# Convolution outputs first and gate pairs as seven block products in the merge of a tuned two-block kernel

## The chip, the cores and the metric

The kernel runs on one core of one Trainium2 chip. The metric is the device time of one execution in microseconds; less is better. The kernel before takes 2105.28 us, the median of three runs (2104.55 to 2105.44).

## What is computed

Two transformer-like blocks on 512 tokens of width 1024, in fp32. The change lies in the merge of the first block, where the gated attention output and the gated convolution output are projected, each is weighted by a sigmoid gate, and the sum is mixed:

```python
def merge_branches(o, g, cb, cc, ch, ga, gb, rows, g_head, w_gla_out, w_conv, w_conv_out, w_mix_out):
    ...
    y_gla = (o * jax.nn.silu(g)) @ w_gla_out
    u = cc * ch
    ...
    y_conv = (cb * uc) @ w_conv_out
    merged = jax.nn.sigmoid(ga) * y_gla + jax.nn.sigmoid(gb) * y_conv
    return merged @ w_mix_out
...
    x = x + gt1[:, None, :] * mix_l
    x = x + gt2[:, None, :] * swiglu(modulate(rmsnorm(x, g_ffn[l]), sh2, sc2), w_ffn_in[l], w_ffn_out[l])
```

Here `ga` and `gb` are two 1024-wide parts of `h @ w_in`, with `h` the modulated, normed input. The shifts, scales and gates (`sh1` to `gt2`) are parts of `silu(c) @ w_ada + b_ada`.

## The kernel before

All tiles are transposed: 128 partitions hold 128 of the 1024 features, `KC` = 8 tiles make a tensor, and the 512 tokens lie along the free axis. Each fp32 product is made of three fp32r products: weights and activations are split into a high and a low part, and for each of the 8 input tiles `products` (L721) issues low × high, high × low and high × high. A **unit** is 128 output features for all tokens: 24 matmuls of 512 columns into one PSUM bank (`pe_unit`, L728).

Weights come one unit at a time, 512 KB, into one of four **slots**. SP starts the load (`sp_unit`, L372) as soon as the low part of the slot's former unit is made. ScalarE copies the high part (`act_hi`, L1560), GpSimd subtracts it from the raw weights and leaves the low part (`pool_lo`, L518), and TensorE runs the unit. Each engine has its own program, written out by hand, and runs it strictly in order; semaphores tie them together. A new load into a slot thus needs the two copies of the former unit, and a new high part needs the former unit's end on TensorE.

The merge (`pe_merge`, `act_merge`, `dve_merge`, `sp_merge`) makes eight rounds, one for each tile of output features. A round is four units in the order slot 1 (gate a, input `h1`), slot 0 (gated output `og`), slot 3 (gate b, `h1`), slot 2 (convolution output `y`), each in the PSUM bank of its number. In round 0 the gate units run ahead of the merge, and then y and og. ScalarE takes the sigmoids out of PSUM, and VectorE multiplies, adds and splits the result (`mg_hi`, `mg_lo`).

VectorE also does the modulation for the second half of the block in here: 32 loads of 512 KB of `w_ada`, into two buffers `ada_w`, four in a round, each followed by one multiply-and-sum on VectorE (L2484). SP starts load number a only when sum a − 2 has read the buffer (`sp_ada`, L419), and load 1 waits for a Silu on ScalarE (L1796) that makes the vector they are multiplied with. The loads stand in SP's queue between the weight loads.

Behind the merge come eight mixing units (`pe_mix`) with `mg_hi` and `mg_lo` as input, with a residual read into `x_res`, and then the first feed-forward. In it, most pairs of hidden units are already done as **blocked forms**: two units for two token halves are a 2 × 2 block matrix product that takes seven block products of sums instead of eight (L1174 to L1176, matmuls of 256 columns). A form there has two sets of weight slots in turn, so that the sums of one are made while the other runs.

The lines that a reader needs besides these: `merge(r)` of `dve_merge` (L2461 on), the gated output's split in `act_gated` (L1766 to L1784), which ends just as the merge begins, and the loop of ScalarE in `act_merge` (L1786 on).

## Time and profile before

| | before |
|---|---|
| median of three runs | 2105.28 us |
| the profiled execution | 2104.85 us |
| its span, from the first to the last instruction | 2103.1 us |
| TensorE busy | 2077.8 us, 99% |
| VectorE busy | 1516.8 us, 72% |
| ScalarE busy | 1007.8 us, 48% |
| GpSimd busy | 782.1 us, 37% |

The times in rows of the trace are microseconds from the span's start. The merge proper begins at 403.68 and the mixing units at 570.1. TensorE's busy share counts matmuls whose records overlap by their pipeline, so the distance from one start to the next is what a matmul costs in a gapless stretch. A wait stands in brackets behind the instruction that ended it, with the engine and line that released it.

### The profile page before, as it was taken

Reading aid. Unit: us, or ns where it says so; the run is one execution under the profiler, and the core shown is the slowest. Engines: PE = TensorE matmul, PEld = TensorE weight load, DVE = VectorE, ACT = ScalarE, POOL = GpSimd, SP = SyncE. Lnnn points to the kernel's source line nnn. Section 1 sums busy time; section 2 is a strip of 40 time slices with the busy share of each in tenths; the row PEclk is TensorE's granted clock in tenths of the full one; section 3 lists DMA queues with packets and bytes.
Section 4 is the critical chain, followed back from the end, with each engine's and each line's share of the span. In section 5 each row is a group of like instructions: output and inputs, shape, how many; then the busy total and the mean of one; then the engine's idle time right before and its main releaser. Section 6 shows DMA issues by size and latency. Waiting matters only on the chain.

```text
span 2103.1 us, 33500 instructions
## 1 busy us (share of the span) xinstructions
PE 2077.8 (99%) x12587; PEld 1800.2 (86%) x12587; DVE 1516.8 (72%) x2318; ACT 1007.8 (48%) x1672; POOL 782.1 (37%) x482
## 2 busy tenths in 40 slices
PE   8999999999999999999999999999999999999997
PEld 6888888788888999998878999998888878999996
DVE  4317655733459877768977989886788877898985
ACT  3415655733344444445564444445666754444433
POOL 2333444344431343334754233333333334233332
PEclk9999999999999999999999999999999999999999
DMA  8221222266542332332133232322222123233231
GB/s 318 81 63 58 81 80 79 62 224 205 175 146 95 96 111 91 114 106 91 46 101 101 85 107 91 118 94 91 81 81 80 57 72 112 71 109 103 91 121 51
DMA packets 60117, 217.49 MB, mean 103 GB/s; under 512 B 6736, under 2 KB 7888, under 8 KB 58832
## 3 DMA queue, kind: packets, MB, share of 16 engines
q1 hardware_dynamic: 59984, 215.68, 31.6%
q8 instruction: 88, 1.44, 0.3%
q14 instruction: 45, 0.37, 0.1%
HBM read 213.55 MB, written 2.10 MB: 103 GB/s over the span
## 4 chain that ended last, share of the span: by engine, by line
PE 90%; DVE 6%; ACT 2%; issue 2%; POOL 0%; DVEq 0%; ACTq 0%; POOLq 0%
PE ps L724 13%; PE ps L725 13%; PE ps L726 13%; PE ps L1176 8%; PE ps L1175 8%; PE ps L1174 8%; PE ps L1189 5%; PE ps L1190 5%; PE ps L1191 5%; PE ps L954 1%; PE ps L953 1%; PE ps L955 1%; PE ps L1426 1%; PE ps L1062 1%; DVE y_lo L2445 1%
## 5 line engine op out<-in xcount | busy, mean ns | idle before, releaser
L518 POOL TENSOR_TENSOR w_lo<-w_raw,w_hi 128x1024 fp32r<-128x1024 f32 (+1 forms) x183 | 438.5, 2417 | 587.4 <-ACT w_hi L1560 582.3
L724 PE MATMUL ps<-h_hi,w_lo 128*128 128x512 f32 x1008 | 399.3, 396 | 3.2 <-DVE h_lo L2204 1.6
L725 PE MATMUL ps<-h_lo,w_hi 128*128 128x512 f32 x1008 | 392.9, 390 | 0.0
L726 PE MATMUL ps<-h_hi,w_hi 128*128 128x512 f32 x1008 | 392.9, 390 | 0.0
L1560 ACT ACTIVATE w_hi<-w_raw 128x1024 fp32r<-128x1024 f32 (+1 forms) x190 | 192.4, 1038 | 166.7 <-PE ps L726 94.6
L1174 PE MATMUL ps<-ht_hi,w_lo 128*128 128x256 f32 x816 | 231.0, 283 | 0.2 <-DVE x L2505 0.2
L1175 PE MATMUL ps<-ht_lo,w_hi 128*128 128x256 f32 x816 | 230.9, 283 | 0.0
L1176 PE MATMUL ps<-ht_hi,w_hi 128*128 128x256 f32 x816 | 230.9, 283 | 0.0
L724 PEld LDWEIGHTS ps<-h_hi,w_lo 128*128 128x128 f32 x1008 | 189.3, 188 | 45.8 <-issue 4.7
L726 PEld LDWEIGHTS ps<-h_hi,w_hi 128*128 128x128 f32 x1008 | 189.2, 188 | 40.5
L725 PEld LDWEIGHTS ps<-h_lo,w_hi 128*128 128x128 f32 x1008 | 189.4, 188 | 36.9 <-issue 1.0
L569 POOL TENSOR_TENSOR w_lo<-w_raw,w_hi 128x512 fp32r<-128x512 f32 x51 | 66.0, 1294 | 352.1 <-ACT p_five L1972 306.7
L1189 PE MATMUL ps<-gu_hi,out_lo 128*128 128x512 f32 x456 | 178.7, 392 | 0.0
L1190 PE MATMUL ps<-gu_lo,out_hi 128*128 128x512 f32 x456 | 178.6, 392 | 0.0
L1191 PE MATMUL ps<-gu_hi,out_hi 128*128 128x512 f32 x456 | 177.4, 389 | 0.0
L1176 PE MATMUL ps<-h_hi,w_hi 128*128 128x256 f32 x612 | 173.2, 283 | 0.0
L1175 PE MATMUL ps<-h_lo,w_hi 128*128 128x256 f32 x612 | 173.1, 283 | 0.0
L1174 PE MATMUL ps<-h_hi,w_lo 128*128 128x256 f32 x612 | 172.7, 282 | 0.4 <-DVE ps L2779 0.4
L1174 PEld LDWEIGHTS ps<-ht_hi,w_lo 128*128 128x128 f32 x816 | 156.7, 192 | 0.3 <-issue 0.3
L1175 PEld LDWEIGHTS ps<-ht_lo,w_hi 128*128 128x128 f32 x816 | 156.7, 192 | 0.0
L1176 PEld LDWEIGHTS ps<-ht_hi,w_hi 128*128 128x128 f32 x816 | 156.7, 192 | 0.0
L2504 DVE TENSOR_TENSOR x<-ps,x 128x512 f32<-128x512 f32 x176 | 119.9, 683 | 21.6 <-PE ps L1191 13.3
(492 smaller groups left out, 4662.0 us busy)
## 6 DMA issues: line engine op xcount, KB each, us to landing
w_raw<-in_w_ffn_in SPq DMA_DIRECT2D x132, 512.0 KB, 3.7
out_raw<-in_w_ffn_out SPq DMA_DIRECT2D x57, 512.0 KB, 5.7
w_raw<-in_w_hg SPq DMA_DIRECT2D x40, 512.0 KB, 4.0
w_raw<-in_w_conv_gate SPq DMA_DIRECT2D x32, 512.0 KB, 3.8
w_raw<-in_w_merge SPq DMA_DIRECT2D x32, 512.0 KB, 4.7
ada_w<-in_w_ada SPq DMA_DIRECT2D x32, 512.0 KB, 4.8
w_raw<-in_w_cp SPq DMA_DIRECT2D x20, 512.0 KB, 3.9
w_raw<-in_w_qkv SPq DMA_DIRECT2D x16, 512.0 KB, 4.2
```

Of the source, the lines that this page charges most:

```text
L518: pool.tensor_tensor(w_lo[s][:, 0:n], raw[s][:, 0:n], w_hi[s][:, 0:n].bitcast(F32), ALU.subtract).then_inc(lo_done[s], 1)
L724: pe.matmul(out, wl, hi, start=first, stop=False)
L725: pe.matmul(out, wh, lo, start=False, stop=False)
L726: return pe.matmul(out, wh, hi, start=False, stop=last)
L1174: pe.matmul(out, f_lo[p][f][:, w], hi, start=(k == 0 and not add), stop=False, skip_group_check=add)
L1175: pe.matmul(out, f_hi[p][f][:, w], lo, start=False, stop=False, skip_group_check=add)
L1176: mm = pe.matmul(out, f_hi[p][f][:, w], hi, start=False, stop=(k == HK - 1), skip_group_check=add)
L1189: pe.matmul(ps[:, bank, :], lo[:, w], gu_hi[:, g, :], start=(first and t == 0), stop=False)
L1190: pe.matmul(ps[:, bank, :], hi[:, w], gu_lo[:, g, :], start=False, stop=False)
L1191: mm = pe.matmul(ps[:, bank, :], hi[:, w], gu_hi[:, g, :], start=False, stop=(last and t == 1))
L1560: act.activation(w_hi[s][:, 0:n], raw[s][:, 0:n], ACT.Copy).then_inc(hi_done[s], 1)
L2504: return dve.tensor_tensor(x[:, n, :], ps[:, bank, :], source[:, n, :], ALU.add)
```

## The change

The order of the merge is new. All eight convolution outputs are computed first, in slots 2 and 0 in turn and banks 1 and 0, and ScalarE copies each to SBUF (`y_out`). Then comes the first gated output. Then come seven **forms**, r = 1 to 7, one for each remaining pair of gate units (gate a and gate b of tile r; those of tile 0 still run ahead of the merge). A form takes the pair as a 2 × 2 block product: four terms of 12 matmuls with 256 columns into banks 2, 3, 6 and 7, then the whole gated output of tile r (24 matmuls with 512 columns, slots 2 and 0 in turn), then three more terms that add onto the first banks. Seven terms are 84 matmuls instead of 48 of twice the columns.

The terms need sums of the four blocks of `h1` (`terms_sum` and `terms_low` on VectorE, with ScalarE's copies in between, once) and sums of the weight blocks of slots 1 and 3 (`weight_sums`, `sum_2_low`, `sums_3_4`, once for each form). There is one set of weight slots for gates, 1 and 3. The modulation sums stand in another order: two between the two batches of term sums, sixteen (`ADA_EARLY` = 18) ahead of the first gate product and `terms_low`, and two in each form. The eight mixing units use the slots in the order 2, 1, 3, 0, 2, 1, 0, 3, and the residual load waits for slot 3's last gate unit instead of slot 2's last unit.

The core of the diff (ScalarE's copies of weight halves, semaphore bases of later stages and the host's packing of weights are left out):

```diff
+G11, G12, G21, G22 = 2, 3, 6, 7
+MERGE_FORMS = KC - 1
+SIDES = (2, 0)
+ADA_EARLY = 18
+MIX_SLOTS = (2, 1, 3, 0, 2, 1, 0, 3)
+MIX_BANKS = (1, 2, 3, 0, 1, 2, 0, 3)
...
+            def unit(s, q):
+                sp_unit(sp, s, q, dram["w_merge"][q - Q_MERGE, s])
+
+            def ada(first, last):
+                for a in range(first, last):
+                    if a >= 2:
+                        sp.wait_ge(S["ada2_used"], a - 1)
+                    sp.dma_start(ada_w[a % 2][:, :], dram["w_ada"][a]).then_inc(S[f"ada_full{a % 2}"], 16)
+
+            for s in range(4):
+                unit(s, Q_MERGE)
+            for s in (2, 0, 1, 3):
+                unit(s, Q_MERGE + 1)
             sp.wait_ge(S["side_val"], 2 * KC)
             sp.dma_start(ada_w[1][:, :], dram["conditions"][0:1].broadcast_to([P, D])).then_inc(S["small_in"], 16)
-            sp.dma_start(ada_w[0][:, :], dram["w_ada"][0]).then_inc(S["ada_full0"], 16)
+            ada(0, 1)
             sp.wait_ge(S["cond_ready"], 3)
-            sp.dma_start(ada_w[1][:, :], dram["w_ada"][1]).then_inc(S["ada_full1"], 16)
-            with sp.Fori(0, 6) as r:
-                for half in range(2):
-                    for s in (2 * half, 2 * half + 1):
-                        sp_unit(sp, s, r + (Q_MERGE + 2), dram["w_merge"][bass.ds(r + 2, 1), s].squeeze(0))
-                    for i in range(2):
-                        sp_ada(sp, 4 * r + (2 * half + 2 + i), i)
...
-            sp.wait_ge(unit_done[2], Q_MERGE + 8)
+            ada(1, 2)
+            for j in range(4, KC + 2):
+                unit(side_slot(j), side_q(j))
+                ada(3 * j - 10, 3 * j - 7)
+            for r in range(1, KC):
+                if r + 1 < KC:
+                    unit(side_slot(r + 1), side_q(KC + r + 1))
+                    unit(1, Q_MERGE + r + 1)
+                    unit(3, Q_MERGE + r + 1)
+                    ada(ADA_EARLY + 2 * r, ADA_EARLY + 2 * r + 2)
+            for q in range(2):
+                for s in MIX_SLOTS[0:4]:
+                    sp_unit(sp, s, Q_MIX + q, dram["w_mix"][q, s])
+            sp.wait_ge(unit_done[3], Q_MERGE + KC)
             sp.dma_start(x_res[:, :, :], dram["x"]).then_inc(S["small_in"], 16)
...
+        def pool_merge(pool):
+            def side(j):
+                pool_lo(pool, side_slot(j), side_q(j))
+
+            def first_lows(r):
+
+                i = r - 1
+                pool.wait_ge(S["form_high"], 4 * i + 1)
+                pool.tensor_tensor(gf_lo[0], g_11, gf_hi[0].bitcast(F32), ALU.subtract).then_inc(S["side_lo"], 1)
+                pool.wait_ge(S["form_high"], 4 * i + 2)
+                pool.tensor_tensor(gf_lo[3], g_21, gf_hi[3].bitcast(F32), ALU.subtract).then_inc(S["side_lo"], 1)
+
+            side(2)
+            side(3)
+            first_lows(1)
+            for j in range(4, KC + 2):
+                side(j)
+            for r in range(1, KC):
+                i, q = r - 1, Q_MERGE + r
+                pool.wait_ge(S["form_sum"], 5 * i + 5)
+                pool.wait_ge(hi_done[1], q + 1)
+                pool.tensor_tensor(gf_lo[0], g_12, gf_hi[0].bitcast(F32), ALU.subtract).then_inc(lo_done[1], 1)
+                pool.wait_ge(hi_done[3], q + 1)
+                pool.tensor_tensor(gf_lo[2], g_22, gf_hi[2].bitcast(F32), ALU.subtract).then_inc(lo_done[3], 1)
+                if r + 1 < KC:
+                    side(KC + r + 1)
+                    first_lows(r + 1)
...
+            def form(r):
+
+                i, q = r - 1, Q_MERGE + r
+                pe.wait_ge(S["sig_a"], r)
+                pe.wait_ge(S["side_lo"], 1 + 2 * i + 1)
+                term(0, G11, block(0, 0)).then_inc(S["side_mm"], 1)
+                if r == 1:
+                    pe.wait_ge(S["sig_b"], 1)
+                    pe.wait_ge(S["side_val"], 2 * KC + 14)
+                pe.wait_ge(S["form_sum"], 5 * i + 3)
+                term(1, G12, summed(T2)).then_inc(S["side_mm"], 1)
+                if r == 1:
+                    pe.wait_ge(S["side_val"], 2 * KC + 16)
+                else:
+                    pe.wait_ge(S["merged"], 2 * r - 1)
+                pe.wait_ge(S["form_sum"], 5 * i + 4)
+                term(2, G21, summed(T3)).then_inc(S["side_mm"], 1)
+                pe.wait_ge(S["side_lo"], 1 + 2 * i + 2)
+                term(3, G22, summed(T1)).then_inc(S["side_mm"], 1)
+                gated(r, 0, KC)
+                pe.wait_ge(S["form_kept"], 3 * i + 1)
+                pe.wait_ge(lo_done[1], q + 1)
+                term(0, G11, block(1, 0), add=True)
+                pe.wait_ge(S["joined"], 5 * i + 2)
+                pe.wait_ge(S["joined"], 5 * i + 4)
+                term(1, G12, block(1, 1), add=True).then_inc(unit_done[1], 1)
+                pe.wait_ge(lo_done[3], q + 1)
+                pe.wait_ge(S["joined"], 5 * i + 5)
+                term(2, G21, summed(T4), add=True).then_inc(unit_done[3], 1)
+
+            for j in range(KC):
+                y_unit(j)
+            gated(0, 0, KC)
+            for r in range(1, KC):
+                form(r)
...
+            for j in range(KC):
+                act.wait_ge(unit_done[side_slot(j)], side_q(j) + 1)
+                if j == 4:
+                    act.wait_ge(S["side_val"], 2 * KC + 12)
+                act.activation(y_out[j][:, :], ps[:, side_bank(j), :], ACT.Copy).then_inc(S["y_read"], 1)
+                side(j + 2)
+                if j == 0:
+                    act.wait_ge(S["split_lo"], 3 * KC)
+                    act.wait_ge(S["small_in"], 32)
+                    act.activation(cond2, ada_w[1][:, :], ACT.Silu).then_inc(S["cond_ready"], 1)
+                if j == 1:
+                    first_high(1)
+                if j == 2:
+                    sums_1_2(1)
+                    sum_3(1)
...
+                    side(KC + r + 1)
+                else:
+                    act_hi(act, MIX_SLOTS[0], Q_MIX)
+                act.wait_ge(unit_done[1], q + 1)
                 act.wait_ge(S["merge_a"], r)
-                act.wait_ge(unit_done[1], q + 1)
-                act.activation(sig_a[:, :], ps[:, 1, :], ACT.Sigmoid).then_inc(S["sig_a"], 1)
-                act_hi(act, 1, q + 1)
-                act_hi(act, 0, q + 1)
-                act.wait_ge(S["merge_b"], r)
+                act.activation(sig_a[:, :].rearrange("p (a n) -> p a n", a=2), ps[:, G11:G12 + 1, 0:HT], ACT.Sigmoid)\
+                   .then_inc(S["sig_a"], 1)
+                if r + 1 < KC:
+                    first_high(r + 1)
+                    sums_1_2(r + 1)
+                else:
+                    act_hi(act, MIX_SLOTS[1], Q_MIX)
                 act.wait_ge(unit_done[3], q + 1)
-                act.activation(sig_b[:, :], ps[:, 3, :], ACT.Sigmoid).then_inc(S["sig_b"], 1)
-                act_hi(act, 3, q + 1)
-                act_hi(act, 2, q + 1)
-                high(r)
+                act.activation(ps[:, G21:G22 + 1, 0:HT], ps[:, G21:G22 + 1, 0:HT], ACT.Sigmoid).then_inc(S["sig_b"], 1)
+                if r + 1 < KC:
+                    sum_3(r + 1)
...
+            def weight_sums(r):
+
+                i = r - 1
+                for s in (1, 3):
+                    dve.wait_ge(raw_full[s], 16 * (Q_MERGE + r) + 16)
+                dve.tensor_tensor(g_x[0][:, :], g_11, g_21, ALU.subtract)
+                dve.tensor_tensor(g_21, g_21, g_22, ALU.add).then_inc(S["form_sum"], 1)
+                dve.wait_ge(S["form_sum"], 5 * i + 1)
+                dve.tensor_tensor(g_x[1][:, :], g_21, g_11, ALU.subtract).then_inc(S["form_sum"], 1)
+
+            def sum_2_low(r):
+
+                dve.wait_ge(S["form_high"], 4 * (r - 1) + 3)
+                dve.tensor_tensor(gf_lo[1], g_x[1][:, :], gf_hi[1].bitcast(F32), ALU.subtract).then_inc(S["form_sum"], 1)
+
+            def sums_3_4(r):
+
+                i = r - 1
+                dve.wait_ge(S["form_high"], 4 * i + 4)
+                dve.tensor_tensor(gf_lo[2], g_x[0][:, :], gf_hi[2].bitcast(F32), ALU.subtract).then_inc(S["form_sum"], 1)
+                dve.wait_ge(S["form_sum"], 5 * i + 4)
+                dve.tensor_tensor(g_x[0][:, :], g_12, g_x[1][:, :], ALU.subtract).then_inc(S["form_sum"], 1)
...
+            terms_sum(0)
+            ada(0, 2)
+            terms_sum(1)
+            weight_sums(1)
+            sum_2_low(1)
+            sums_3_4(1)
+            ada(2, ADA_EARLY)
+            merge_b(0)
+            terms_low()
+            for r in range(1, KC):
+                merge(r - 1)
+                form(r)
+                ada(ADA_EARLY + 2 * (r - 1), ADA_EARLY + 2 * r)
+                if r + 1 < KC:
+                    weight_sums(r + 1)
+                    sum_2_low(r + 1)
+                merge_b(r)
+                if r + 1 < KC:
+                    sums_3_4(r + 1)
+            merge(KC - 1)
+            merge_low(KC - 1)
```

Three places where the instructions stand in another order.

**ScalarE, from the last gated output to the start of the merge.** Before (`w_hi_53` to `w_hi_56` are slots 0 to 3, `og_hi_165` the last gated tile, `ada_w_179` holds the conditions):

```order
L1560 ACTIVATE w_hi_56<-w_raw_52 128x1024 [waits unit_done3,raw_full3]
L1766 ACTIVATE ps<-g_sb 128x512 [waits split_lo]
L1772 ACTIVATE og_hi_163<-ps 128x512 [waits side_val]
L1766 ACTIVATE ps<-g_sb 128x512 [waits split_lo]
L1772 ACTIVATE og_hi_164<-ps 128x512 [waits side_val]
L1772 ACTIVATE og_hi_165<-ps 128x512 [waits side_val]
L1782 ACT_TABLE_LOAD
L1782 ACTIVATE sig_a<-ps 128x512 [waits unit_done1]
L1784 ACTIVATE sig_b<-ps 128x512 [waits unit_done3]
L1560 ACTIVATE w_hi_53<-w_raw_49 128x1024 [waits unit_done0,raw_full0,split_lo]
L1560 ACTIVATE w_hi_55<-w_raw_51 128x1024 [waits unit_done2,raw_full2]
L1796 ACT_TABLE_LOAD
```

After:

```order
L1903 ACTIVATE og_hi_164<-ps 128x512 [waits side_val]
L1903 ACTIVATE og_hi_165<-ps 128x512 [waits side_val]
L1909 ACT_TABLE_LOAD
L1909 ACTIVATE sig_a<-ps 128x512 [waits unit_done1]
L1911 ACTIVATE sig_b<-ps 128x512 [waits unit_done3]
L1947 ACTIVATE y_out_183<-ps 128x512 [waits unit_done2]
L1691 ACTIVATE w_hi_55<-w_raw_51 128x1024 [waits unit_done2,raw_full2]
L1952 ACT_TABLE_LOAD [waits small_in]
L1952 ACTIVATE ps<-ada_w_179 128x1024 [waits split_lo]
L1947 ACTIVATE y_out_184<-ps 128x512 [waits unit_done0]
L1691 ACTIVATE w_hi_53<-w_raw_49 128x1024 [waits unit_done0,raw_full0]
L1922 ACTIVATE w_hi_54<-w_raw_50 128x512 [waits unit_done1,raw_full1]
```

Behind the sigmoids now stands the copy of the first convolution output, and then the weights of slot 2 for the third unit. The copies of the gates' slots 1 and 3 for round 1, of which the first row before shows one, are gone from among the gated outputs; slot 1's comes as a half (128x512) behind the second convolution output.

**SP, the first modulation loads.** Before (`w_raw_49` to `w_raw_52` are the raw weights of slots 0 to 3; the loop's rows):

```order
L372 ISA [waits lo_done0]
L372 DMA w_raw_49<-in_w_merge 128x1024
L372 ISA [waits lo_done1]
L372 DMA w_raw_50<-in_w_merge 128x1024
L418 ISA
L419 ISA [waits ada2_used]
L419 DMA ada_w_178<-in_w_ada 128x1024
L419 ISA [waits ada2_used]
L419 DMA ada_w_179<-in_w_ada 128x1024
```

After, from the second modulation load on:

```order
L454 DMA ada_w_179<-in_w_ada 128x1024 [waits cond_ready]
L402 DMA w_raw_51<-in_w_merge 128x1024 [waits lo_done2]
L454 DMA ada_w_178<-in_w_ada 128x1024 [waits ada2_used]
L454 DMA ada_w_179<-in_w_ada 128x1024 [waits ada2_used]
L454 DMA ada_w_178<-in_w_ada 128x1024 [waits ada2_used]
L402 DMA w_raw_49<-in_w_merge 128x1024 [waits lo_done0]
L454 DMA ada_w_179<-in_w_ada 128x1024 [waits ada2_used]
L454 DMA ada_w_178<-in_w_ada 128x1024 [waits ada2_used]
L454 DMA ada_w_179<-in_w_ada 128x1024 [waits ada2_used]
L402 DMA w_raw_51<-in_w_merge 128x1024 [waits lo_done2]
```

Before, two weight loads and two modulation loads alternate. After, one weight load stands between three modulation loads, each of which waits for a sum on VectorE.

**GpSimd, the gate weights from form to form.** Before, the loop over rounds subtracts whole slots 0, 1, 2, 3 in turn:

```order
L518 TENSOR_TENSOR w_lo_57<-w_raw_49,w_hi_53 128x1024 [waits unit_done0,hi_done0]
L518 TENSOR_TENSOR w_lo_58<-w_raw_50,w_hi_54 128x1024 [waits unit_done1,hi_done1]
L518 TENSOR_TENSOR w_lo_59<-w_raw_51,w_hi_55 128x1024 [waits unit_done2,hi_done2]
L518 TENSOR_TENSOR w_lo_60<-w_raw_52,w_hi_56 128x1024 [waits unit_done3,hi_done3]
L522 REGISTER_ALU
L522 COMPARE_AND_BRANCH
```

After, the end of the convolution outputs, the first form's second half and the second form's first half (rows with 128x512 are halves of slots 1 and 3, of one and the same set):

```order
L550 TENSOR_TENSOR w_lo_57<-w_raw_49,w_hi_53 128x1024 [waits unit_done0,hi_done0]
L550 TENSOR_TENSOR w_lo_59<-w_raw_51,w_hi_55 128x1024 [waits unit_done2,hi_done2]
L550 TENSOR_TENSOR w_lo_57<-w_raw_49,w_hi_53 128x1024 [waits unit_done0,hi_done0]
L699 TENSOR_TENSOR w_lo_58<-w_raw_50,w_hi_54 128x512 [waits hi_done1,form_sum]
L701 TENSOR_TENSOR w_lo_60<-w_raw_52,w_hi_56 128x512 [waits hi_done3]
L550 TENSOR_TENSOR w_lo_59<-w_raw_51,w_hi_55 128x1024 [waits unit_done2,hi_done2]
L686 TENSOR_TENSOR w_lo_58<-w_raw_50,w_hi_54 128x512 [waits form_high]
L688 TENSOR_TENSOR w_lo_58<-w_raw_52,w_hi_54 128x512 [waits form_high]
```

The two subtractions that wait on `form_high` make the first low parts of the next form, and stand behind the gated output's slot. `form_high` counts ScalarE's copies of halves, the first of which waits for the end of the former form's use of slot 1.

## Rows read from the trace of the kernel before

**Rows 1.** The page: TensorE's granted clock in 40 slices, and the chain that ended last.

```profile
PEclk9999999999999999999999999999999999999999
...
PE 90%; DVE 6%; ACT 2%; issue 2%; POOL 0%; DVEq 0%; ACTq 0%; POOLq 0%
```

**Rows 2.** Timeline of TensorE in the merge loop: start us, us, engine line operation.

```profile
445.02 0.39 PE L724 MATMUL ps<-og_hi,w_lo 128*128 128x512 f32 x1
...
466.79 0.39 PE L724 MATMUL ps<-og_hi,w_lo 128*128 128x512 f32 x1
```

**Rows 3.** The same in the first feed-forward: a blocked form's start, and the next output unit.

```profile
725.12 0.28 PE L1174 MATMUL ps<-h_hi,w_lo 128*128 128x256 f32 x1
...
730.88 0.40 PE L1189 MATMUL ps<-gu_hi,out_lo 128*128 128x512 f32 x1
```

**Rows 4.** Busy time by windows: window, length, busy time of each engine, clock, DMA.

```profile
680.00:860.00 180.00, 179.40 (x1244) 167.77 (x1243) 143.75 (x215) 77.76 (x139) 66.26 (x64) 1.00 0.31 100
```

**Rows 5.** Timeline of TensorE at the merge's opening; in brackets idle time and releaser.

```profile
403.68 0.48 PE L724 MATMUL ps<-y_hi,w_lo 128*128 128x512 f32 x1
...
417.70 0.49 PE L724 MATMUL ps<-h_hi,w_lo 128*128 128x512 f32 x1 [0.30 <-ACT sig_a L1782]
```

**Rows 6.** Timeline of ScalarE there: sigmoid a, two weight copies, the Silu.

```profile
416.96 0.60 ACT L1782 ACTIVATE sig_a<-ps 128x512 f32<-128x512 f32 x1
...
417.93 2.01 ACT L1560 ACTIVATE w_hi<-w_raw 128x1024 fp32r<-128x1024 f32 x2
...
421.25 1.03 ACT L1796 ACTIVATE ps<-ada_w 128x1024 f32<-128x1024 f32 x1
```

**Rows 7.** The page, costliest groups: GpSimd's weight subtractions, busy us and mean ns.

```profile
L518 POOL TENSOR_TENSOR w_lo<-w_raw,w_hi 128x1024 fp32r<-128x1024 f32 (+1 forms) x183 | 438.5, 2417 | 587.4 <-ACT w_hi L1560 582.3
```

**Rows 8.** Timeline of VectorE in the merge: modulation sums, each the reader of one load.

```profile
426.02 1.22 DVE L2484 CUSTOM_DVE_ANT_0 ada_w<-ada_w,ps 128x1024 f32<-128x1024 f32 x1 [1.36 <-DMA ada_w<-in_w_ada]
...
442.84 1.21 DVE L2484 CUSTOM_DVE_ANT_0 ada_w<-ada_w,ps 128x1024 f32<-128x1024 f32 x1
...
443.98 1.22 DVE L2484 CUSTOM_DVE_ANT_0 ada_w<-ada_w,ps 128x1024 f32<-128x1024 f32 x1
...
447.90 1.22 DVE L2484 CUSTOM_DVE_ANT_0 ada_w<-ada_w,ps 128x1024 f32<-128x1024 f32 x1 [2.69 <-DMA ada_w<-in_w_ada]
...
449.94 1.22 DVE L2484 CUSTOM_DVE_ANT_0 ada_w<-ada_w,ps 128x1024 f32<-128x1024 f32 x1 [0.81 <-DMA ada_w<-in_w_ada]
...
573.41 1.21 DVE L2484 CUSTOM_DVE_ANT_0 ada_w<-ada_w,ps 128x1024 f32<-128x1024 f32 x1
...
574.54 1.22 DVE L2484 CUSTOM_DVE_ANT_0 ada_w<-ada_w,ps 128x1024 f32<-128x1024 f32 x1
...
578.23 1.22 DVE L2484 CUSTOM_DVE_ANT_0 ada_w<-ada_w,ps 128x1024 f32<-128x1024 f32 x1 [2.47 <-DMA ada_w<-in_w_ada]
...
580.99 1.22 DVE L2484 CUSTOM_DVE_ANT_0 ada_w<-ada_w,ps 128x1024 f32<-128x1024 f32 x1 [1.53 <-DMA ada_w<-in_w_ada]
```

**Rows 9.** Timeline of VectorE at the feed-forward's terms: first of six sums, low parts.

```profile
657.64 1.22 DVE L2643 TENSOR_TENSOR h_up<-h_hi,h_lo 128x1024 f32<-128x1024 f32 x1
...
662.44 2.44 DVE L2663 TENSOR_TENSOR ht_lo<-h_sum,ht_hi 128x1024 fp32r<-128x1024 f32 x2
```

**Rows 10.** Timelines of ScalarE and GpSimd: first high part of a form, its low part.

```profile
668.47 0.62 ACT L1894 ACTIVATE w_hi<-w_raw 128x512 fp32r<-128x512 f32 x1
...
669.16 1.29 POOL L534 TENSOR_TENSOR w_lo<-w_raw,w_hi 128x512 fp32r<-128x512 f32 x1 [49.72 <-ACT w_hi L1894]
```

**Rows 11.** Timelines of VectorE and GpSimd in the mixing units.

```profile
590.95 0.75 DVE L2498 SCALAR_TENSOR_TENSOR hs_lo<-x,amp,hs_hi 128x512 fp32r<-128x512 f32 x1 [0.80 <-ACT hs_hi L1820]
...
610.51 2.06 DVE L2498 SCALAR_TENSOR_TENSOR hs_lo<-x,amp,hs_hi 128x512 fp32r<-128x512 f32 x1 [0.79 <-ACT hs_hi L1820]
...
609.62 2.40 POOL L518 TENSOR_TENSOR w_lo<-w_raw,w_hi 128x1024 fp32r<-128x1024 f32 x1 [1.71 <-ACT w_hi L1560]
```

**Rows 12.** Timeline of VectorE: its first residual operation in the mixing units.

```profile
589.41 0.75 DVE L2505 SCALAR_TENSOR_TENSOR x<-ps,mod,x_res 128x512 f32<-128x512 f32 x1 [6.17 <-DMA x_res<-in_x]
```

315 lines of the change are left out of this document (214 added, 101 removed).

## Prediction

> **What bounds the kernel now.** I read the chain of work that ended last first. TensorE has 90% of it [rows 1], and the slices show its granted clock at 9, which is 90% of full speed or more, in all 40. So only two things change the time here: fewer or cheaper matmuls, and gaps in TensorE's stream. I then read TensorE's timeline in the merge loop. The matmul that begins a round with the gated output starts at 445.02, and the one that begins the next round at 466.79 [rows 2]. That is 21.77 us for four units of 24 matmuls with 512 columns, or 0.2268 us per matmul and 5.44 per unit, with no gap. In the first feed-forward, the blocked form that the change copies starts at 725.12 and the output matmul after its 48 matmuls of 256 columns starts at 730.88 [rows 3]: 0.120 each. That stage is fed nearly always, 179.40 us busy of 180 [rows 4], but it has two sets of weight buffers. Last I read the opening of the merge on each engine, because there the change reorders most.
>
> **1. Matmuls removed.** Seven gate pairs cost 48 matmuls of 0.2268 each before (10.88) and 84 of 0.120 after (10.08). The saving is 0.80 a pair, **5.6 us** in all. All other units keep their number and shape.
>
> **2. Old waits removed.** Before, the first two units (48 matmuls, 10.88 us) lie between 403.68 and 417.70 [rows 5], 14.02 us, because the gated output is still being split. After, the second unit is a convolution output whose input and weights are there. The saving is **3.1 us**. With these two and no new wait, the profiled run of 2104.85 would become 2096.1.
>
> **3. The third unit's weights.** After 403.68, two units run gapless to 414.6. The third takes slot 2 again. ScalarE copies its high half only after the last gated output, a table load, the two sigmoids from 416.96 on, and a new copy of the first result. Before, ScalarE was free for the next weights at 417.93 [rows 6]. The new copy is as long as a sigmoid: (417.93 − 416.96) / 2 = 0.49. The weight copy takes 1.0 (2.01 for two) and GpSimd's subtraction 2.42 [rows 7]. So the unit starts at 417.93 + 0.49 + 1.0 + 2.42 + 0.1 for hand-overs, about 422.0, a wait of 7.4 us.
>
> **4. The modulation loads in front of the first form.** This is the largest term. Behind VectorE's ops for the terms and weights stand 16 modulation sums (numbers 2 to 17), then one gate product, and only then the low parts without which the form's second block can't run. Before, the sums of a round had the whole round of 21.8 us, four at a time.
> When do they begin? The Silu that releases load 1 ends at 422.3 [rows 6], and before, sum 1 then began at 426.02 [rows 8]. It ends at 427.2. Six ops of the second terms batch take 662.44 − 657.64 = 4.8 [rows 9], to 432.0. Three weight sums, two low parts and one more difference, each half of a 1.22 us op [rows 9], take some 0.65 each (3.9), and between them ScalarE makes two high copies at 0.62 [rows 10]. That gives 436.5 without a collision. One more thing can lie in the way: the op at 610.51 takes 2.06 while GpSimd subtracts from 609.62 to 612.02 and ends just after it, against 0.75 for the same line at 590.95 [rows 11]. The new ops with two SBUF inputs run beside GpSimd's subtractions, so I take one such delay, 1.5, and 438 as the start.
> How fast do they go? There are two buffers, and a load waits until the sum before last has read its buffer. From a sum to the next one in the same buffer I read 442.84 to 447.90 (5.06), 443.98 to 449.94 (5.96), 573.41 to 578.23 (4.82) and 574.54 to 580.99 (6.45) [rows 8], with other weight loads in the queue, as there will be after. The mean is 5.57 per pair of sums. Seven steps of a pair from sum 2 lead to sum 16: 438 + 39.0 = 477.0. Sum 17 follows 449.94 − 447.90 = 2.04 later and takes 1.22. Then come the gate product (0.6) and two low parts (2.44, rows 9). The form's second block starts at 483.4 with 0.1 for the hand-over. Gapless it would start at 403.68 + 9 × 5.44 + 12 × 0.12 = 454.1. So **29.3 us** are lost, and part 3 lies within them. So does the wait of the fifth unit: GpSimd has its weights queued behind the second low part of the first form, which waits for a weight sum on VectorE (432.0 + 2 × 0.65 = 433.3); it starts at 433.3 + 0.62 + 1.29 + 2.42 + 0.2 = 437.8. So do the waits of units six to nine: each of their raw loads is queued on SP behind three modulation loads.
> Bounds: loops of 4.82 and a start at 436.5 give 22.6; loops of 6.45 and a start at 439 give 36.5.
>
> **5. The form's third block** needs the other two low parts: 2.44 − 1.44 of the second block's own time, **1.0 us**.
>
> **6. Hand-over between forms, six times.** There is one set of gate weights. From the end of the sixth product of a form, ScalarE takes the sigmoid (0.49) and copies the next high part (0.62), and GpSimd subtracts (1.29) [rows 10]. With some 0.4 for semaphores this is 2.8. The seventh product covers 12 × 0.12 = 1.44 of it. So TensorE waits 1.4 us, **8.4 us** in all. Before, a form of the feed-forward has the other set ready, which is why that stage shows hardly any wait [rows 4]; that is no evidence for one set. The next block's low part is made in the shadow of these steps and of the first block's 1.44; if GpSimd delays it as in rows 11, 1 us more is lost at each, 6 in all. The bounds are 1.0 and 2.4 per hand-over, 6 to 14.
>
> **7. Costed at nothing.** The copies of the convolution results replace nothing on the path: ScalarE waits for TensorE there. The last mixed result's low part is hidden behind 2 × 21 matmuls (9.5 us) of the mixing units that don't use it. The residual load is released by the end of the last gate unit, which comes just ahead of the mixing units as before; before, VectorE waits 6.17 for it [rows 12] and TensorE goes on in other banks. If that cover is too short, a microsecond or two is lost. The mixing units' slots follow the order in which they come free. The feed-forward and all behind it are only shifted.
>
> **Sum:** −5.6 − 3.1 + 29.3 + 1.0 + 8.4 = +30.0. On the profiled run that is 2134.9. The median of the runs is 2105.28, 0.4 above it, so I forecast **2135**. By the bounds of parts 4 and 6: 2104.85 − 8.7 + 22.6 + 1 + 6 + 0.4 = 2126, and 2104.85 − 8.7 + 36.5 + 1 + 14 + 0.4 = 2148. As these ends hardly come together, the case's own range is 2126 to 2144.
>
> A page bears on part 4. The Trainium skill, "SBUF — State Buffer", section "Who interferes with whom", says that a VectorE instruction with two SBUF inputs and a GpSimd instruction exclude each other, and whichever starts second waits for the other's end. By that rule the trace agrees in rows 11. Taken for every new op with two SBUF inputs, it would put several GpSimd ops of 2.4 or 1.29 in the way, and the sum would come out 3 to 6 us higher.
>
> **Rivals.**
> *The loads run ahead (about 2121).* The gaps between sums could be due to SP's order in the old loop and not to the load's own length. If a pair takes 3.6 us or less (two thirds of a unit, since three sums come with each unit), the chain of sums is hidden. What is left: the third unit's 7.4, the fifth's start at about 437.8 (4.9 late), and the sixth, whose raw load stands behind a load that waits for sum 2: 439.2 + 0.5 for the issues + 3.7 for the load (422.3 to 426.02) + 1.0 + 2.42 + 0.3 = 447.1 instead of 443.3 (3.8). That is 16.1, and 2104.85 − 8.7 + 16.1 + 8.4 + 0.4 = 2121. For it: after a sum, the next in the other buffer can come 2.04 later. Against it: no pair in rows 8 is under 4.8.
> *The other side (about 2096): not slower.* If every copy and load were ready as in the feed-forward, only parts 1 and 2 would be left: 2096.1 + 0.4. This decides where the third unit's weights are split by 414.6, pairs of sums come within 3.6 and a hand-over takes no more than 1.44. For it speaks rows 4. Against it, each of the three conditions is missed in a row: 417.93 before the copies even begin, 4.8, and 2.8.
> *TensorE's clock falls (about 2153).* The trace of before shows the full clock all through, but also no gap of several microseconds in the merge. After the waits of parts 3 and 4 the matmuls may come at the 1.2 GHz level, that is at twice the interval. If all of the units from the third to the gated output ran so, they would take 422 + 7 × 10.88 = 498.2, and the second block would start at 501 instead of 483.4: +17.6. If only part of each unit does, it is absorbed, because two units are paced by six sums, that is three pairs of 5.57, or 8.4 us a unit.
> The Trainium skill, "TensorE: Matmul & The Clock Gate", "Part 1: The HAM clock gate", says that the slow level is the default and activity lifts it; that is the reason for this rival, and no row of before tests it.
>
> **How the numbers follow.** The sum above has 0.70, the hidden loads 0.12, the clock 0.12, the other side 0.06. The range 2118 to 2152 takes in the first two cases, and of the clock's case the milder half; it leaves out the other side, the worst of the clock, and the tails. About 0.2% (4 us) is what a measurement of this kernel can tell from no change. Half of the other side's 0.06 would be within it: faster 0.03, same 0.03, slower 0.94.
>
> **What would show it.** In the new trace: convolution unit three should start near 422, the first form's second block near 483, with VectorE's wait on modulation loads in front of its low parts; forms should follow each other in about 10.08 + 5.44 + 1.4 = 16.9 us, with TensorE's wait put down to GpSimd's low part. If the second block starts near 470 the loads run ahead; if the granted clock there is about half, the third rival holds; if forms follow in 15.5, part 6 is wrong. Most likely to be wrong is part 4's loop, at 7 us for each microsecond of it.

## The result and the profile after

The changed kernel takes 2140.06 us, the median of six runs (2139.35 to 2146.93), against 2105.28 before. The ratio is 1.0172, with a 95% interval of 1.0157 to 1.0187. So it is slower, by 34.8 us in the medians, which is under 2% but clear of the noise; the forecast was 2135, with 2118 to 2152 as the range. The profiled execution took 2139.65 us, with a span of 2137.9.

The page of the changed kernel shows TensorE at 97% instead of 99%, and a smaller share for it in the chain that ended last (before, [rows 1]):

```profile
PE 2082.3 (97%) x12839; PEld 1813.3 (85%) x12839; DVE 1580.8 (74%) x2411; ACT 1025.0 (48%) x1727; POOL 787.9 (37%) x496
...
PE 86%; DVE 7%; ACT 3%; issue 2%; DMA 2%; POOL 0%; DVEq 0%; ACTq 0%; SPq 0%
```

Two rows tell in which stage the loss lies. Before, the first convolution unit starts at 403.68 [rows 5] and the first mixing matmul at 570.14, 166.46 us for the merge (TensorE):

```profile
570.14 0.39 PE L724 MATMUL ps<-mg_hi,w_lo 128*128 128x512 f32 x1
```

After, they start at 404.22 and 605.01, 200.79 us. What follows is as long as before: 2137.9 − 605.01 = 1532.9 after, 2103.1 − 570.14 = 1533.0 before. So 34.3 us of the loss lie in the merge; the other 0.5 lies ahead of it (last section).

TensorE's timeline there (start us, us, engine line operation; in brackets the idle time before it and what ended it): the first convolution unit, the third one, the next matmul of that, the second and third block of the first form, its gated output, the first block of the second and of the third form, the first mixing unit.

```profile
404.22 0.48 PE L785 MATMUL ps<-y_hi,w_lo 128*128 128x512 f32 x1
...
422.73 0.77 PE L785 MATMUL ps<-y_hi,w_lo 128*128 128x512 f32 x1 [7.37 <-POOL w_lo L550]
423.29 0.63 PE L786 MATMUL ps<-y_lo,w_hi 128*128 128x512 f32 x1
...
487.12 0.55 PE L1189 MATMUL ps<-h1t_hi,w_lo 128*128 128x256 f32 x1 [5.01 <-issue]
...
490.43 0.39 PE L1189 MATMUL ps<-h1t_hi,w_lo 128*128 128x256 f32 x1 [0.40 <-DVE h1t_lo L2694]
...
493.40 0.40 PE L785 MATMUL ps<-og_hi,w_lo 128*128 128x512 f32 x1
...
504.54 0.36 PE L1189 MATMUL ps<-h_hi,w_lo 128*128 128x256 f32 x1 [1.21 <-POOL w_lo L686]
...
521.51 0.36 PE L1189 MATMUL ps<-h_hi,w_lo 128*128 128x256 f32 x1 [1.21 <-POOL w_lo L686]
...
605.01 0.40 PE L785 MATMUL ps<-mg_hi,w_lo 128*128 128x512 f32 x1
```

TensorE's waits in the merge (for what, us in total, times, longest):

```profile
PE ps L785 <- POOL w_lo L550: 19.9, 6, 7.4
PE ps L1189 <- POOL w_lo L686: 7.2, 6, 1.2
PE ps L1189 <- issue: 5.0, 1, 5.0
PE ps L1189 <- DVE h1t_lo L2694: 0.4, 1, 0.4
```

The third unit starts at 422.7 after 7.37 us of waiting. The first form's second block starts at 487.1; the profile puts that wait down to "issue", and VectorE's timeline tells what it was: one op of the first terms batch, a weight sum's low part, sums number 2, 16 and 17, the gate product, and the four low parts.

```profile
420.30 2.83 DVE L2685 TENSOR_TENSOR h_sum<-h_down,h_sum 128x512 f32<-128x512 f32 x1
...
435.99 2.84 DVE L2718 TENSOR_TENSOR w_lo<-g_x,w_hi 128x512 fp32r<-128x512 f32 x1
...
439.48 1.21 DVE L2663 CUSTOM_DVE_ANT_0 ada_w<-ada_w,ps 128x1024 f32<-128x1024 f32 x1
...
479.55 1.22 DVE L2663 CUSTOM_DVE_ANT_0 ada_w<-ada_w,ps 128x1024 f32<-128x1024 f32 x1 [2.12 <-DMA ada_w<-in_w_ada]
...
482.03 1.22 DVE L2663 CUSTOM_DVE_ANT_0 ada_w<-ada_w,ps 128x1024 f32<-128x1024 f32 x1 [1.25 <-DMA ada_w<-in_w_ada]
...
483.18 1.57 DVE L2730 TENSOR_TENSOR mrg_b<-sig_b,y_out 128x512 f32<-128x512 f32 x1
484.68 5.70 DVE L2694 TENSOR_TENSOR h1t_lo<-h_sum,h1t_hi 128x1024 fp32r<-128x1024 f32 x4
```

Sum 17 ends at 483.2, and TensorE goes on as soon as two low parts are there. The same loads held ScalarE too: its copies of the terms' high parts, which the low parts need, begin at 481.67, behind the copy of the tenth unit's weights, whose load stands behind modulation loads in SP's queue.

```profile
480.71 1.06 ACT L1691 ACTIVATE w_hi<-w_raw 128x1024 fp32r<-128x1024 f32 x1 [6.00 <-DMA w_raw<-in_w_merge]
```

Then the forms follow each other at 521.51 − 504.54 = 16.97 us.

### The profile page after: what moved, and what is told of

The parts are those of the page before. It is cut to its first block, busy times and chain, and to the rows that moved or that the text cites. A ratio compares the mean times of both kernels' runs of the same rounds, so it can differ in the third digit from the quotient of the medians.

```text
span 2137.9 us, 33971 instructions
## 1 busy us (share of the span) xinstructions
PE 2082.3 (97%) x12839; PEld 1813.3 (85%) x12839; DVE 1580.8 (74%) x2411; ACT 1025.0 (48%) x1727; POOL 787.9 (37%) x496
## 4 chain that ended last, share of the span: by engine, by line
PE 86%; DVE 7%; ACT 3%; issue 2%; DMA 2%; POOL 0%; DVEq 0%; ACTq 0%; SPq 0%
PE ps L785 11%; PE ps L786 11%; PE ps L787 11%; PE ps L1307 8%; PE ps L1306 8%; PE ps L1305 8%; PE ps L1320 5%; PE ps L1321 5%; PE ps L1322 5%; DMA ada_w<-in_w_ada 2%; PE ps L1014 1%; PE ps L1015 1%; PE ps L1016 1%; PE ps L1189 1%; PE ps L1191 1%
## 5 line engine op out<-in xcount | busy, mean ns | idle before, releaser
L550 POOL TENSOR_TENSOR w_lo<-w_raw,w_hi 128x1024 fp32r<-128x1024 f32 (+1 forms) x169 | 405.5, 2418 | 553.1 <-ACT w_hi L1691 548.1
L785 PE MATMUL ps<-h_hi,w_lo 128*128 128x512 f32 x896 | 355.9, 397 | 2.1 <-DVE h_lo L2398 0.8
L786 PE MATMUL ps<-h_lo,w_hi 128*128 128x512 f32 x896 | 349.6, 390 | 0.0
L787 PE MATMUL ps<-h_hi,w_hi 128*128 128x512 f32 x896 | 349.5, 390 | 0.0
L1691 ACT ACTIVATE w_hi<-w_raw 128x1024 fp32r<-128x1024 f32 (+1 forms) x176 | 177.7, 1036 | 144.2 <-PE ps L1016 56.1
L785 PEld LDWEIGHTS ps<-h_hi,w_lo 128*128 128x128 f32 x896 | 168.4, 188 | 40.2 <-issue 4.0
L787 PEld LDWEIGHTS ps<-h_hi,w_hi 128*128 128x128 f32 x896 | 168.4, 188 | 35.9
L786 PEld LDWEIGHTS ps<-h_lo,w_hi 128*128 128x128 f32 x896 | 168.6, 188 | 32.8 <-issue 1.0
```

Of the source, the lines that this page charges most:

```text
L550: pool.tensor_tensor(w_lo[s][:, 0:n], raw[s][:, 0:n], w_hi[s][:, 0:n].bitcast(F32), ALU.subtract).then_inc(lo_done[s], 1)
L785: pe.matmul(out, wl, hi, start=first, stop=False)
L786: pe.matmul(out, wh, lo, start=False, stop=False)
L787: return pe.matmul(out, wh, hi, start=False, stop=last)
L1691: act.activation(w_hi[s][:, 0:n], raw[s][:, 0:n], ACT.Copy).then_inc(hi_done[s], 1)
```

## The experiments

The first 180 us of the program differ by some 2 us between the profiled executions, in a stage that no edit touches (last section). So the table also gives the length of the merge in each of them, from the first convolution matmul to the first mixing matmul.

| kernel | median, us | first convolution to first mixing matmul, us |
|---|---|---|
| before | 2105.28 | 166.46 |
| changed | 2140.06 | 200.79 |
| 4 sums ahead of the low parts instead of 16 (e1) | 2120.46 | 179.48 |
| 10 sums ahead (e2) | 2126.07 | 186.76 |
| 20 sums ahead (e7) | 2154.22 | 212.42 |
| third unit's weights early (e3) | 2141.72 | 200.65 |
| gated output cut in two (e4) | 2131.84 | 191.62 |
| all together (e5) | 2103.44 | 162.28 |
| all together, uncut (e6) | 2109.00 | 168.30 |
| all together, sums spread further (e8) | 2105.61 | 166.13 |

My theory was the prediction's: the first form waits for a chain of modulation sums that is paced by two load buffers, the other waits of the opening lie inside that wait, and one set of gate weights costs 1.4 us at each of six hand-overs. The rivals were that slot refills and GpSimd cost the time and not the sums, and that the waits add up.

**e1, 4 sums ahead.** VectorE's order and SP's loads with other counts:

```diff
-ADA_EARLY = 18
+ADA_EARLY = 6
+ADA_FORMS = (4, 4, 4, 4, 4, 4, 2)
...
-                ada(3 * j - 10, 3 * j - 7)
+                ada(2 + ADA_EARLY * (j - 4) // 6, 2 + ADA_EARLY * (j - 3) // 6)
...
-                ada(ADA_EARLY + 2 * (r - 1), ADA_EARLY + 2 * r)
+                first = ADA_EARLY + sum(ADA_FORMS[0:r - 1])
+                ada(first, first + 2)
                 if r + 1 < KC:
                     weight_sums(r + 1)
+                ada(first + 2, first + ADA_FORMS[r - 1])
+                if r + 1 < KC:
                     sum_2_low(r + 1)
```

> Only 4 modulation sums (numbers 2 to 5) stand between the weight sums and the first form's low parts, instead of 16; forms 1 to 6 do four sums each and form 7 two. SP loads one instead of three modulation loads behind each of the six weight loads. Theory (the first form's second block waits for the chain of sums and the weight loads queued behind it): the second block moves from 487.1 to about 467 (fifth unit at 438.4, five units of 5.44 and one block of 1.44), so the kernel takes 2140.1 - 20 = about 2120. Rival 1 (the loss is in slot refills and GpSimd, not in the sums): under 5 us gained, 2135 to 2140. Rival 2 (the loads only move: twice as many sums in each form lengthen the forms): form period over 17 us, gain under 10.

Measured: 2120.46 us (2120.22 to 2120.79; 1.0068 of before, 1.0052 to 1.0085). TensorE's second block, and VectorE's last sum ahead of the low parts and the low parts themselves:

```profile
467.69 0.28 PE L1191 MATMUL ps<-h1t_hi,w_lo 128*128 128x256 f32 x1
...
449.87 1.22 DVE L2665 CUSTOM_DVE_ANT_0 ada_w<-ada_w,ps 128x1024 f32<-128x1024 f32 x1 [1.30 <-DMA ada_w<-in_w_ada]
...
463.54 6.00 DVE L2696 TENSOR_TENSOR h1t_lo<-h_sum,h1t_hi 128x1024 fp32r<-128x1024 f32 x4 [11.84 <-ACT h1t_hi L1963]
```

The second block is at 467.7. VectorE now waits 11.84 us for the high parts, that is for the end of the eighth convolution unit, where it had no wait before. The forms keep their 16.97 us with four sums each (483.71, 500.68 and 517.65 are their starts). The theory holds, and both rivals fall. The edit moves the sums on VectorE and the loads in SP's queue together, and TensorE's waits for weights in the units shrink with it, from 19.9 to 10.2 us; no run moves one without the other. Behind four sums the second block is still 467.69 − 404.70 − 50.43 = 12.6 us later than it would be without a gap; e5 takes most of that away.

**e2, 10 sums ahead.** As e1 with 12 and (3, 3, 3, 3, 3, 3, 2).

> A dose between: 10 sums (2 to 11) ahead of the low parts, forms with three sums each (the last with two), two modulation loads behind each weight load. Theory: three pairs fewer at 5.72 each put the second block at 487.1 - 17.2 = about 470, so about 2123. The step from 10 to 4 sums (e1) then gives only 3 us more, because the fifth unit's start at 438.4 and the units behind it become the bound. Rival 1: 2135 to 2140 again. A rival by which each sum costs the same all the way: 2123 here, but 2106 in e1.

Measured: 2126.07 us (2125.76 to 2126.56), 3 us above what I expected. The second block, the first and last sum, the low parts:

```profile
473.35 0.36 PE L1191 MATMUL ps<-h1t_hi,w_lo 128*128 128x256 f32 x1 [0.64 <-issue]
...
439.15 2.75 DVE L2722 TENSOR_TENSOR g_x<-w_raw,g_x 128x512 f32<-128x512 f32 x1
441.82 1.21 DVE L2665 CUSTOM_DVE_ANT_0 ada_w<-ada_w,ps 128x1024 f32<-128x1024 f32 x1
...
466.33 1.22 DVE L2665 CUSTOM_DVE_ANT_0 ada_w<-ada_w,ps 128x1024 f32<-128x1024 f32 x1 [1.97 <-DMA ada_w<-in_w_ada]
...
469.52 7.09 DVE L2696 TENSOR_TENSOR h1t_lo<-h_sum,h1t_hi 128x1024 fp32r<-128x1024 f32 x4 [1.15 <-ACT h1t_hi L1963]
```

From the first to the last sum there are nine steps in 24.5 us, 2.72 each, near the theory's 2.86. But the chain begins 2.1 us later than in the changed kernel (2.3, of which 0.2 is the merge's own later start), because the op at 439.15 takes 2.75 instead of 0.69; then the low parts wait 1.15 for ScalarE, and the four take 7.09 instead of 5.70. These ops have two inputs in SBUF and meet GpSimd's (last part of the next section).

**e7, 20 sums ahead.** As e1 with 22 and (2, 2, 2, 2, 2, 0, 0).

> The changed kernel with 20 instead of 16 sums ahead of the first form's low parts; the last two forms then have none. Theory (each sum ahead costs half a loop of two buffers, 2.86 us): 2140.1 + 4 x 2.86 = about 2151.5. Rival (the sums fit between other waits, and what was moved out of the last forms gives something back): under 2145.

Measured: 2154.22 us (2153.04 to 2156.09). The merge is 212.42 − 200.79 = 11.6 us longer, 2.9 us for each of the four sums; the theory gave 11.4. Of the other 2.5 us, 1.6 lie behind the merge: from the first mixing matmul on this execution took 1534.5 us instead of 1532.9, as those of e1 and e4 did, in stages that no edit touches. All three show a stretch of some 3 us there with a granted clock near half (0.51 from 1733.2 to 1736.4 in e7), and the changed kernel shows none.

So a sum ahead costs 2.9 us from 16 to 20, 2.3 from 10 to 16 (14.0 for six, with e2's collisions in it) and 1.2 from 4 to 10 (7.3 for six), where the units' own starts become the bound. The flattening is what the theory asked for; a rival with the same price all the way falls.

**e3, the third unit's weights early.** ScalarE copies them, and the first convolution result, among the gated outputs:

```diff
+                if j == 4:
+                    act_hi(act, side_slot(2), side_q(2))
                 if j + 2 < KC:
                     silu(j + 2)
+                if j == 5:
+                    act.wait_ge(unit_done[2], Q_MERGE + 1)
+                    act.activation(y_out[0][:, :], ps[:, side_bank(0), :], ACT.Copy).then_inc(S["y_read"], 1)
...
```

> ScalarE copies the third unit's weights and the first convolution result while it is still at the gated output, so the third unit starts at about 415.5 instead of 422.7. All else as in the changed kernel. Theory: the 7.4 us wait lies inside the wait for the chain of sums, so the time stays at 2139 to 2141. Rival (the waits of the units add up): 7 us gained, 2133.

Measured: 2141.72 us (2141.22 to 2144.88). TensorE's first, fourth and fifth unit with their waits, and the second block:

```profile
405.87 0.48 PE L785 MATMUL ps<-y_hi,w_lo 128*128 128x512 f32 x1
...
427.81 0.77 PE L785 MATMUL ps<-y_hi,w_lo 128*128 128x512 f32 x1 [5.08 <-POOL w_lo L550]
...
439.81 0.76 PE L785 MATMUL ps<-y_hi,w_lo 128*128 128x512 f32 x1 [4.54 <-POOL w_lo L550]
...
487.83 0.55 PE L1189 MATMUL ps<-h1t_hi,w_lo 128*128 128x256 f32 x1 [5.26 <-issue]
```

The third unit has no wait any more. The fourth and fifth wait instead, 5.08 and 4.54, and the second block comes 81.96 us after the first unit's start, against 82.90. The merge takes 200.65 us instead of 200.79; that the profiled execution is 1.5 us longer comes from the stage ahead, as the merge begins 1.65 us later. A wait of 7.4 us was taken away for nothing: it lay inside a longer one.

**e4, the gated output cut in two.**

```diff
-                gated(r, 0, KC)
+                gated(r, 0, KC // 2)
...
                 term(2, G21, summed(T4), add=True).then_inc(unit_done[3], 1)
+                gated(r, KC // 2, KC)
```

> The gated output's unit is cut in two: its first four input tiles stay between the first four and the last three block products, its last four follow the seventh block product. 12 matmuls (2.7 us) then lie between forms. Theory (the hand-over needs 2.9 us from the end of the sixth product, of which the seventh covers 1.44): forms follow every 15.5 us instead of 16.97, TensorE no longer waits at their start, and the kernel takes 2140.1 - 8.7 = about 2131.5. Rival (the joins on VectorE and the low parts then come too late for the sixth and seventh product, since only half a unit covers them): forms stay near 17 us, no gain or a loss.

Measured: 2131.84 us (2131.39 to 2131.99). TensorE has no gap over the forms (window, length, busy us and count of TensorE, its weight loads, VectorE, ScalarE and GpSimd, clock, DMA):

```profile
503.30:588.00 84.70, 84.70 (x589) 79.33 (x588) 65.21 (x108) 39.85 (x72) 43.58 (x28) 1.00 0.49 164
```

Forms now follow every 15.56 us, and the merge is 9.2 us shorter, 6 × 1.41 = 8.5 of it by the hand-overs. In the uncut kernel the step that TensorE waited for shows on ScalarE and GpSimd: the sigmoid right after the sixth product, the copy of the next high part, its low part.

```profile
501.94 0.60 ACT L1986 ACTIVATE sig_a<-ps 128x512 f32<-128x512 f32 x1 [5.71 <-PE ps L1191]
502.43 0.62 ACT L1922 ACTIVATE w_hi<-w_raw 128x512 fp32r<-128x512 f32 x1
...
503.13 1.27 POOL L686 TENSOR_TENSOR w_lo<-w_raw,w_hi 128x512 fp32r<-128x512 f32 x1 [5.72 <-ACT w_hi L1922]
```

From 501.94 to 503.13 + 1.27 = 504.40, and TensorE begins at 504.54. The chain is 2.6 us, and 2.9 from the start of the sixth product's last matmul, at 501.62.

**e5, all together.** e1 and e4, and: the third and fourth unit's weights and the first two results go ahead of the sigmoids, and the terms' high parts ahead of the tenth unit's weights; SP loads the fifth to ninth unit's weights ahead of loads 2 on; GpSimd takes the fifth to seventh unit's low parts ahead of the first form's; the sums 0 to 3 stand behind the weight sums and 4 and 5 behind the low parts.

```diff
-            side(2)
-            side(3)
+            for j in range(2, 7):
+                side(j)
             first_lows(1)
-            for j in range(4, KC + 2):
+            for j in range(7, KC + 2):
                 side(j)
...
-            ada(0, 2)
             terms_sum(1)
             weight_sums(1)
             sum_2_low(1)
             sums_3_4(1)
-            ada(2, ADA_EARLY)
+            ada(0, 4)
             merge_b(0)
             terms_low()
+            ada(4, ADA_EARLY)
```

> All waits named so far are taken away together: four modulation sums ahead of the low parts, two behind them, four in each of forms 1 to 6 and two in form 7; ScalarE splits the third and fourth units' weights ahead of the sigmoids; SP loads the weights of the fifth to ninth units ahead of the modulation loads 2 on; GpSimd splits the fifth to seventh units' weights ahead of the first form's; ScalarE makes the terms' high parts ahead of the tenth unit's weights; the gated output's unit is cut in two halves as in the run before. Theory (waits in series behind one another, each named by its engine): the second block starts at 455 to 457 instead of 487.1, the third follows it without the 2 us, forms follow every 15.5 us: 2140.1 - 31 - 2 - 8.7 = about 2098, 7 us faster than the kernel before. Rival (a further feed of the units, hidden so far, is next): second block at 462 or later, 2105 or more.

Measured: 2103.44 us over eleven runs (2102.2 to 2108.24), 0.9990 of before with 0.9981 to 0.9999. That is 1.8 us less, a smaller step than the 2.4 us by which the profiled executions differ in the program's start, so the merge is the better measure. The waits that TensorE has left in the merge, and the low part that stands behind two sums:

```profile
PE ps L1195 <- DVE w_lo L2731: 1.8, 2, 1.4
PE ps L791 <- POOL w_lo L556: 0.8, 2, 0.5
```

```profile
470.49 1.21 DVE L2682 CUSTOM_DVE_ANT_0 ada_w<-ada_w,ps 128x1024 f32<-128x1024 f32 x1
...
471.63 1.22 DVE L2682 CUSTOM_DVE_ANT_0 ada_w<-ada_w,ps 128x1024 f32<-128x1024 f32 x1
...
472.77 0.69 DVE L2731 TENSOR_TENSOR w_lo<-g_x,w_hi 128x512 fp32r<-128x512 f32 x1
```

The second block starts 456.42 − 404.35 = 52.1 us after the first unit, against 82.9 in the changed kernel and 50.4 gapless, and the merge is 4.2 us shorter than before. The opening came out as forecast. Of the 5 us that the forecast was too low, 3.0 lie in the forms, 2.1 of them at the second blocks of forms 2 and 3, where a weight sum's low part stands behind two modulation sums; and 1.6 lie behind the merge (1534.5 us for the rest of the program), nearly all in one wait of TensorE in a stage that no edit touches.

**e6, the same uncut.**

> The same without the cut of the gated output's unit. Theory: the hand-over is independent of the opening, so the kernel takes 8.7 us more than the run before, about 2107, that is the kernel before within 0.2%. Rival (the cut gains only because the forms were behind on modulation sums or loads): the two take the same time within 2 us.

Measured: 2109.00 us (2106.6 to 2109.25), 1.0012 of before (1.0002 to 1.0021). TensorE waits at six forms again:

```profile
PE ps L1195 <- POOL w_lo L692: 7.3, 6, 1.2
```

The medians are 5.6 us apart, not 8.7, but the rival (under 2 us) falls. The merge is 6.0 us longer than in e5. With the 2.1 us that e5 lost at second blocks and this kernel doesn't, the cut is worth 8.1 here and 8.5 in e4. So opening and hand-over are two separate losses, and each can be had back alone.

**e8, sums spread further.** As e5, but with sums 0 and 1 among the terms, 2 to 5 ahead of the low parts, 6 and 7 behind them, then (3, 3, 4, 4, 4, 4, 2), and with SP's loads moved to match.

> As the run with all changes together, but the modulation sums are spread further ahead: sums 0 and 1 stand between the terms and the weight sums, 2 to 5 ahead of the low parts, 6 and 7 behind them, then three in forms 1 and 2, four in forms 3 to 6 and two in form 7; SP puts loads 2 and 3 between the seventh, eighth and ninth units' weights. In the run before, TensorE waited at the second block of forms 2 and 3 for a weight sum's low part that stood behind a pair of modulation sums (1.4 and 0.4 us). Theory: these two waits go, with their restarts about 2.5 us, so 2103.4 - 2.5 = about 2101. Rival (the opening is now delayed by what was moved into it): the second block starts later than 456.4 and the gain is lost, 2103 or more.

Measured: 2105.61 us (2105.17 to 2111.07), 1.0002 of before (0.9993 to 1.0011). The rival holds. The second blocks of later forms have no wait, and from the first form's gated output to the mixing units this run is 2.7 us shorter than e5 (the theory gave 2.5). But the first form's second block comes 1.4 us later after the first unit, and its third block has a wait (TensorE), with the low parts (VectorE) and GpSimd beside them:

```profile
463.22 0.43 PE L1199 MATMUL ps<-h1t_hi,w_lo 128*128 128x256 f32 x1 [3.47 <-DVE h1t_lo L2717]
...
455.27 7.90 DVE L2717 TENSOR_TENSOR h1t_lo<-h_sum,h1t_hi 128x1024 fp32r<-128x1024 f32 x4
...
456.90 2.99 POOL L560 TENSOR_TENSOR w_lo<-w_raw,w_hi 128x1024 fp32r<-128x1024 f32 x1 [7.59 <-ACT w_hi L1702]
```

After that wait TensorE ran at half the clock (0.54 from 463.22 to 466.90), and nothing else was late: the third and fourth block took 467.70 − 463.22 = 4.48 us instead of 2.88. Two more sums ahead of the low parts, a subtraction of GpSimd on top of them and the clock cost more than the two waits that went.

## Why the prediction held, point by point

**Saved matmuls and old waits (parts 1 and 2).** Without a gap the new merge would take 9 × 5.443 + 7 × (10.08 + 5.443) = 157.7 us, and the old one 30 × 5.443 + 3.1 = 166.4; it took 166.46. Of the 8.7 us between them, e5 shows 4.2 in the merge; the rest is what it still loses ahead of the second block (1.6) and in the forms (2.7 more than e4). Forms without a gap are shown by e4, 15.56 us each against 3 × 5.443 = 16.33 for the same units before.

**The third unit (part 3).** Forecast 422.0, measured 422.73, with 0.54 of it from the later start of the whole merge. That it costs nothing by itself was right (e3).

**The sums ahead of the first form (part 4).** Forecast 29.3 us lost, measured 487.12 − 404.22 − 50.43 = 32.5. The mechanism is shown by e1, e2 and e7; four sizes were a little small. The chain began 0.9 us later than forecast, with the later start of the merge taken off: two ops of 0.69 behind sum 1 took 1.17 and 2.84, where I had allowed for one delay of 1.5. A third one, at 420.30, took 2.83, but it stands ahead of sum 1, which waited 1.24 for its load all the same. (The sum that gave 436.5 counts one of the two high copies; one was waited for, 0.70.) Its seven steps took 479.55 − 439.48 = 40.1 instead of 39.0, or 5.72 a pair. Sum 17 came 2.48 behind sum 16 and not 2.04. The gate product and two low parts took 3.9 instead of 3.1, because the product waited for GpSimd (1.57 instead of 0.6).

**The third block (part 5).** Forecast 1.0, measured 493.40 − 487.12 − 3 × 1.44 = 1.96. Only 0.40 is a wait, because the second block itself ran slowly: the granted clock was 0.50 from 487.1 to 490. But the clock did not set the time. The third block needs the third and fourth low part, and in e2 it comes 476.66 − 473.35 = 3.31 us behind the second block at the full clock, as here, 490.43 − 487.12 = 3.31, at half. In both, the two low parts took 3.4 us instead of 2.44, with a subtraction of GpSimd in their way (486.48 to 488.16 here, 473.80 to 475.53 in e2). First the changed kernel, VectorE and GpSimd; then e2, VectorE, the window of TensorE's second block (the clock, 1.00, is third from the end) and the third block:

```profile
486.95 3.43 DVE L2694 TENSOR_TENSOR h1t_lo<-h_sum,h1t_hi 128x1024 fp32r<-128x1024 f32 x2
486.48 1.68 POOL L699 TENSOR_TENSOR w_lo<-w_raw,w_hi 128x512 fp32r<-128x512 f32 x1 [2.28 <-ACT w_hi L1969]
...
473.17 3.44 DVE L2696 TENSOR_TENSOR h1t_lo<-h_sum,h1t_hi 128x1024 fp32r<-128x1024 f32 x2
473.35:475.00 1.65, 1.65 (x12) 1.45 (x12) 1.65 (x2) 0.30 (x1) 1.20 (x1) 1.00 0.00 0
476.66 0.39 PE L1191 MATMUL ps<-h1t_hi,w_lo 128*128 128x256 f32 x1 [1.65 <-DVE h1t_lo L2696]
```

So 0.9 of the 0.96 that this part lacked is VectorE's delay beside GpSimd, which I had allowed for in part 4 and not here.

**The hand-overs (part 6).** Forecast 1.4 each, measured 16.97 − 15.52 = 1.45; 8.7 us for six instead of 8.4. The profile names GpSimd's low part as releaser, as forecast, and e4 gives 8.5 back.

**Costed at nothing (part 7).** From the first mixing matmul on nothing changed, 1532.9 against 1533.0. VectorE waited longer for the residual load, and TensorE did not.

Together: 32.5 + 1.96 + 8.7 − 8.7 = 34.4 against 30.0 forecast. All the terms that were off came out too small, so no two of them cancelled.

**The rivals.** Hidden loads: no, the pairs took 5.72 and not 3.6. Faster: no, by all three of its conditions. The clock: it did fall, though the time came out by the main case. The granted clock of a stretch before the first long wait and of the one after it (columns as above):

```profile
404.30:415.10 10.80, 10.80 (x50) 8.83 (x48) 7.04 (x11) 7.20 (x14) 0.00 (x0) 1.00 0.00 0
422.73:428.41 5.68, 5.68 (x13) 4.43 (x14) 4.41 (x7) 1.61 (x3) 3.62 (x2) 0.50 0.74 275
```

After 7.37 us without a matmul the third unit ran at 0.50, the 1.2 GHz level: starts are 0.43 apart (423.29 to 423.72, and so on) until 428.84, then 0.227 again. The same shows behind the waits of 5.43 and 3.67 us, from 449.55 to 452.5 (0.50) and from 467 to 470 (0.53), and at the second block. It was absorbed each time, as the rival's own condition said for the units: TensorE's next wait ended with a low part that depends on loads or on VectorE, as in part 5. Where no other wait follows it costs time, as in e8, 1.6 us.

**The rule on VectorE and GpSimd.** Between sums 1 and 2, two ops with two SBUF inputs took 0.5 and 2.2 us longer than their 0.69, the gate product and first low parts 0.8 longer, and the next two low parts 0.9, where I had allowed 1.5 in all. The longest of them, from 435.99 to 438.83, ends 0.55 us behind a subtraction of GpSimd that had begun first (GpSimd):

```profile
435.47 2.81 POOL L550 TENSOR_TENSOR w_lo<-w_raw,w_hi 128x1024 fp32r<-128x1024 f32 x1
```

By the rule of the Trainium skill, "SBUF — State Buffer", section "Who interferes with whom", I had put the sum 3 to 6 us higher, at 2138 to 2141, and the measured 2140 lies there. The traces agree with the rule also in what is not stretched: the modulation sum, with one input from PSUM, takes 1.21 or 1.22 us in every row above. That the time lies in the band is in part luck all the same: of the 4.4 us that the sum lacked, some 2.6 come from such delays (0.9 at the chain's start, 0.8 behind the sums, 0.9 in part 5), 1.5 from the loop of loads and 0.3 from the hand-overs.
